# The rows of a bias table read forward: a flipped table copied out to full bands in DRAM

### Which function is being tuned?

```python
i = jnp.arange(Q_BLOCK)[:, None]          # Q_BLOCK = 128
m = jnp.arange(2 * Q_BLOCK)[None, :]
rel = Q_BLOCK + i - m
band = (rel >= 0) & (rel <= w_sub)
bias = rel_bias[relative_bucket(rel * dilation)]   # (32 buckets, 16 heads)
s = jnp.einsum('brhnqd,brhnkd->brhnqk', qb, kk) * scale + bias
s = jnp.where(valid, s, NEG_INF)
```

### What was edited?

The table is made with its distances flipped. Once, after the second row of gains is asked for, GpSimd copies it within DRAM to a new tensor of 16 x 128 x 256 values, in which every head's band is spelled out; it waits for that copy before the next statistics. The band transfers then read this tensor, and the addition reads the band forward.

```diff
@@ shape_constants
-    n = np.maximum(np.arange(3 * P) - (P - 1), 0)
+    n = np.maximum(2 * P - 1 - np.arange(3 * P), 0)
@@ build
-        bands = bass.AP(bias_rows.tensor, bias_rows.offset, [[3 * P, NH], [1, P], [1, 2 * P]])
+        bands = nc.dram_tensor("bands", [NH, P, 2 * P], F32, kind="Internal").ap()
+        ROWS_TO_BANDS = bass.AP(bias_rows.tensor, bias_rows.offset + (P - 1), [[3 * P, NH], [-1, P], [1, 2 * P]])
@@ gpsimd
             load_post(norm_gains[0, 3:4, :])
+            pool.dma_start(bands, ROWS_TO_BANDS).then_inc(bias_stored, 16)
+            pool.wait_ge(bias_stored, 32)
             stats(1)
@@ head_bias
                 pool.tensor_tensor(bias[:, b], mask_b[:, :, :],
-                                   band[:, ::-1].rearrange("p (g s) -> p g s", g=1).broadcast_to([P, NG, 2 * P]),
+                                   band.rearrange("p (g s) -> p g s", g=1).broadcast_to([P, NG, 2 * P]),
                                    ALU.add).then_inc(bias_made, 1)
```

### What does the profiler show before the change?

One profiled execution on the slowest core, in us unless ns is written; L12 is line 12 of the kernel. 1 busy time (PEld: TensorE's weight loads), 2 busy tenths in 40 slices (PEclk: granted clock), 3 DMA queues, 4 the chain that ended last, 5 costly groups with the idle time before them and its releaser, 6 DMA issues.

```text
span 832.7 us, 13244 instructions
## 1 busy us (share of the span) xinstructions
PE 819.3 (98%) x4907; PEld 726.4 (87%) x4907; DVE 495.3 (59%) x644; ACT 382.7 (46%) x485; POOL 60.1 (7%) x74
## 2 busy tenths in 40 slices
PE   8999999999999999999999999999999999999997
PEld 7999977888888888899999999999988888888885
DVE  5888887664645557755454545545545674555553
ACT  6666576444334347544434434443436453434331
POOL 0000003000000001211111111111001100000000
PEclk9999999999999999999999999999999999999999
DMA  7544673865565544754454454446442566545611
GB/s 224 167 129 124 205 227 124 289 217 182 174 223 177 176 127 117 201 164 120 128 164 139 131 156 122 120 126 183 166 139 77 195 236 211 192 159 194 200 52 51
DMA packets 158802, 135.47 MB, mean 163 GB/s; under 512 B 5176, under 2 KB 149168, under 8 KB 158768
## 3 DMA queue, kind: packets, MB, share of 16 engines
q1 hardware_dynamic: 157296, 130.75, 49.9%
q0 software_dynamic: 1376, 4.22, 2.3%
q10 hardware_dynamic: 96, 0.04, 0.0%
HBM read 133.91 MB, written 1.07 MB: 162 GB/s over the span
## 4 chain that ended last, share of the span: by engine, by line
PE 92%; ACT 3%; DVE 2%; DMA 1%; issue 1%; SPq 0%; POOL 0%; DVEq 0%; POOLq 0%; ACTq 0%
PE ps L994 19%; PE ps L996 18%; PE ps L995 18%; PE ps L1000 8%; PE ps L1002 7%; PE ps L1001 7%; PE ps L1258 4%; PE ps L1234 2%; PE ps L1247 2%; PE ps L1232 2%; PE ps L1136 1%; DVE w_lo L641 1%; PE ps L1067 1%; DMA raw<-in_w_qkv_a 1%; ACT w_hi L412 1%; DMA raw<-in_w_kv_b 1%
## 5 line engine op out<-in xcount | busy, mean ns | idle before, releaser
L641 DVE TENSOR_TENSOR w_lo<-raw,w_hi 128x2048 fp32r<-128x2048 f32 (+2 forms) x146 | 292.9, 2022 | 41.3 <-ACT w_hi L412 38.9
L412 ACT ACTIVATE w_hi<-raw 128x2048 fp32r<-128x2048 f32 (+2 forms) x146 | 234.5, 1626 | 51.8 <-PE ps L1002 32.5
L994 PE MATMUL ps<-w_hi,xt 128*128 128x512 f32 x352 | 139.4, 396 | 0.0
L996 PE MATMUL ps<-w_hi,xt 128*128 128x512 f32 x352 | 137.3, 390 | 0.0
L995 PE MATMUL ps<-w_lo,xt 128*128 128x512 f32 x352 | 137.1, 390 | 0.0
L538 ACT ACTIVATE work<-ps,stat 128x256 f32<-128x256 f32 x44 | 20.9, 475 | 205.1 <-PE ps L996 205.1
L1000 PE MATMUL ps<-xt,w_hi 128*128 128x256 f32 x384 | 111.5, 290 | 1.5 <-DVE xt L649 1.5
L1002 PE MATMUL ps<-xt,w_lo 128*128 128x256 f32 x384 | 109.2, 284 | 0.0
L1001 PE MATMUL ps<-xt,w_hi 128*128 128x256 f32 x384 | 109.2, 284 | 0.0
L994 PE MATMUL ps<-w_hi,ot 128*128 128x512 f32 x240 | 94.8, 395 | 0.0
L996 PE MATMUL ps<-w_hi,ot 128*128 128x512 f32 x240 | 93.5, 390 | 0.0
(11 more groups left out here) (121 smaller groups left out, 1146.2 us busy)
## 6 DMA issues: line engine op xcount, KB each, us to landing
raw<-in_w_gate_up SPq DMA_DIRECT2D x88, 512.0 KB, 4.7
raw<-in_w_kv_b SPq DMA_DIRECT2D x96, 256.0 KB, 3.6
raw<-in_w_down SPq DMA_DIRECT2D x22, 1024.0 KB, 4.9
raw<-in_w_qkv_a SPq DMA_DIRECT2D x24, 512.0 KB, 4.8
raw<-in_w_q_b SPq DMA_DIRECT2D x48, 256.0 KB, 3.7
raw<-in_w_o_a SPq DMA_DIRECT2D x4, 1024.0 KB, 5.3
raw<-in_w_o_b SPq DMA_DIRECT2D x4, 1024.0 KB, 5.8
work<-in_norm_gains POOLq DMA_DIRECT2D x4, 512.0 KB, 4.7
```

The source lines that it names most:

```text
L412: act.activation(w_hi[:, s % CUT, 0:size(s)], raw[:, s % RAW, 0:size(s)], ACT.Copy).then_inc(hi_made, 1)
L641: dve.tensor_tensor(w_lo[:, c, 0:n], raw[:, s % RAW, 0:n], w_hi[:, c, 0:n].bitcast(F32), ALU.subtract).then_inc(lo_made, 1)
L994: mm(out, xs[0], ws[0], start=start, stop=False)
L996: return mm(out, xs[1], ws[0], start=False, stop=stop)
```

### How fast was the old version?

| What | Value |
|---|---|
| Time, median of 3 runs | 831.92 us (831.07 to 834.35) |
| The profiled execution: its time, its span | 834.35 us, 832.7 us |
| TensorE busy | 819.3 us, 98% |
| VectorE busy | 495.3 us, 59% |
| ScalarE busy | 382.7 us, 46% |
| GpSimd busy | 60.1 us, 7% |
| DMA | 135.47 MB, mean 163 GB/s |
| Software DMA queue (GpSimd's) | 1376 packets, 4.22 MB, 2.3% of 16 engines |
| The 16 band transfers | 128.0 KB each, 3.6 us to landing |

### Faster or slower?

The kernel now needs 0.57% more time.

The changed kernel took 836.86 us (median of 6 runs, 834.19 to 839.65), the kernel before 832.34 us in the same comparison (median of 6, 831.07 to 835.13). The ratio is 1.0057, with a 95% interval of 1.0035 to 1.0080: slower by about 4.5 us, and outside the stated range of 829.8 to 835.5 us.

The account below looks back on a forecast made before the run. The prediction took TensorE to set the end, with 92% of the last chain. Sum: 831.9 - 0 (additions) + 0 (copy) + 0 to 1 (collision) = 832; predicted 832.0 us, range 829.8 to 835.5.

Parts of the forecast that it names:

- TensorE sets the end and GpSimd doesn't: Whole kernel: TensorE's matmuls make up 92% of the chain that ended last, GpSimd, which the change touches, 0%.
- the forward read is worth nothing at the end: GpSimd's sixteen bias additions, 27.9 us in all, run one to two heads ahead of their reader; claimed effect 0 us.
- the 13 us of GpSimd time named as a possible saving: GpSimd's bias additions and band-transfer waits: about 13 us saved if forward order halved each, none of it at the end.
- the band transfers would stay at 3.6 us: Band transfers feeding the additions: they read 128 rows of 1 KB as before, so 3.6 us was left unchanged.
- the copy takes 10 to 20 us and hides from GpSimd's own work: Copy issued at about 143.6 us: landing near 165 to 185 us, hidden by 130 us before GpSimd's next work; cost 0.
- six cut units: TensorE during the copy: always busy, six cut units ahead, some 5 us each, so a transfer twice as long is absorbed.
- ScalarE's 0.4 us of waiting for transfers: ScalarE between 140 and 200 us: only 0.4 us waiting for a transfer, taken to show that loads wait for buffers.
- the loader's 56.0 us of waiting for VectorE: Weight-load queue: 56.0 us waiting for VectorE in thirteen waits, taken to show that loads wait for buffers.
- the collision costs 0 to 1 us: Copy meeting the weight stream, DMA engines 0.79 to 0.89 busy from 143 to 175 us: 0 to 1 us added.
- The named bad case: Copy takes 40 us of the shared engines, drains the cut units, TensorE stalls some 10 us: 842 us; slower 0.12.

### Why was the prediction wrong?

**The main cause.** The one-time copy of 2 MB within DRAM, issued at 143 us right behind the boundary between the first attention and its SwiGLU, holds up the loading of one weight unit; TensorE then waits 2.73 us for it and loses another 1.7 us at a lower clock, 4.4 us of the 4.5 us measured (836.86 against 832.34 us, ratio 1.0057). (A unit is a block of weights that is loaded and then cut into a high and a low part before TensorE can use it.) The copy alone, added to the kernel before, gave a ratio of 1.0042 (1.0024 to 1.0060). The full change with the copy held back until that one unit is cut, 17 us later, gave 0.9999 (0.9979 to 1.0020).

**That TensorE sets the end and GpSimd doesn't: right.** GpSimd has 0% of the chain in both kernels.

**That the forward read is worth nothing at the end: right.** With that alone changed the ratio was 1.0004 (0.9985 to 1.0023). Even the 13 us of GpSimd time named as a possible saving aren't there: one addition took 1742 ns forward and 1746 backwards. That the band transfers would stay at 3.6 us was wrong, they took 2.4 us, but off the path.

**That the copy takes 10 to 20 us and hides from GpSimd's own work: right, with luck in the working.** It landed 16.4 us after its issue, at 160 us and not at 165 to 185, some 160 us ahead of GpSimd's next work at 319.5 us. The working had it take 19 us of all sixteen engines. It took about 6.8 us of them (56.0% - 11.0% of the 15 us from 145 to 160, an estimate), spread over 16.4 us beside the weights.

**That "six cut units" stand ahead of TensorE, so that a transfer twice as long is absorbed: wrong, and this is the step that failed.** Six is the number of cut buffers, not how many are filled at that moment. From 138 to 143 us the DMA share was 0.00 in the kernel before: ScalarE and VectorE were making the new stream's operand, so few weights were cut, and no transfer ran behind them. TensorE meanwhile used up what lay ready. At 143 us it was working on the first two units of the SwiGLU; of those ahead of it one was cut (at 142.3 us), and the next two were done at 144.9 and 147.5 us. The critical unit, the seventh, was cut at 159.9 us in the kernel before, and TensorE came to it about 3.4 us later. VectorE's cuts and TensorE's first matmuls of the seventh unit and of the tenth, which has the same place in the next step:

```profile
157.62 2.29 DVE L641 TENSOR_TENSOR w_lo<-raw,w_hi 128x2048 fp32r<-128x2048 f32 x1 [3.51 <-ACT w_hi L412]
...
168.58 2.29 DVE L641 TENSOR_TENSOR w_lo<-raw,w_hi 128x2048 fp32r<-128x2048 f32 x1
```

```profile
163.27 0.39 PE L994 MATMUL ps<-w_hi,xt 128*128 128x512 f32 x1
...
180.06 0.39 PE L994 MATMUL ps<-w_hi,xt 128*128 128x512 f32 x1
```

One step later the lead has grown from 3.4 to 9.2 us (180.06 against 170.87). Counted to the 163.1 us at which TensorE ran dry in the changed kernel, whose times there are 0.3 us earlier, the first lead is 3.5 us. The copy pushed the cut back by 6.2 us: 6.2 - 3.5 = 2.7 us of stall. With half the copy at that place the push was 3.3 us, under the slack, and the ratio 0.9993 (0.9973 to 1.0013). In mid-SwiGLU, from 220 us, the whole copy pushed a cut by 1.6 us, far less than the lead, and cost nothing (0.9991, 0.9971 to 1.0012).

**That ScalarE's 0.4 us of waiting for transfers, and the loader's 56.0 us of waiting for VectorE, show room: a misreading.** Both were true and neither measures slack. A wait of 0.4 us says that hardly any transfer came later than ScalarE wanted it; how much later one might have come has to be read from when TensorE needs what is cut from it. The 56.0 us are a sum over 13 waits, and say nothing of the one load that had no room.

**That the collision costs 0 to 1 us: the term that was mis-sized; it measured 4.4.** The share of the DMA engines from 143 to 175 us, 0.79 to 0.89, said that a copy there would delay the loads, but not whether TensorE would notice: with the copy started behind the critical unit the share was 0.98 from 163 to 183 us, and TensorE didn't wait. Between 145 and 160 us the weights moved 2.31 MB instead of 3.87, while GpSimd's queue moved 2.62 MB instead of 0.52 and took 56.0% of the engines' time instead of 11.0%. In the middle of this stretch the split goes with the size of the packets. From 150 to 155 us the two queues moved almost the same number of packets, 370 and 375, but those of the copy carried 1.51 MB / 370 = 4.1 KB and those of the weights 0.38 MB / 375 = 1.0 KB. The Trainium skill, DMA: Bandwidth & Descriptors, section "Queues, rings and completion order", says that an engine serves its queues in turn, one packet at a time. The trace agrees in this stretch, with 370 against 375. When the copy was started behind the critical unit, the weights too came in packets of 4.1 KB from 167 to 171 us, and the queues moved 178 and 179 packets, 0.73 MB each. With only half the copy made the counts from 150 to 155 us were 245 and 719, with the engines as busy, and why they were not one for one there stays open. A copy in small packets was not tried, so how much of the push of 6.2 us it would take away stays open.

**The clock after a stall: a cost that the sum didn't have.** The named bad case (the copy drains the cut units and TensorE stalls) was the right mechanism with the wrong condition: it asked for a copy of 40 us, and 16.4 us sufficed. Its price of some 10 us of stall was too high, 2.73 us measured, and it had no term for the 1.7 us at the lower clock.

### What carries over to other kernels?

Before a transfer is put into a "quiet" stretch, look at when the unit loaded beside it is first used, not at how busy the engines are and not at how many buffers there are: here the lead of the prefetching ring was 3.4 us just behind a stage in which its fillers did other work, and 9.2 us one step later. Look also at the size of the packets: a transfer whose packets are four times those of the loads beside it took four fifths of the bytes. A one-time transfer that is needed only much later should wait on the consumer's progress past that point; here 17 us of delay turned a loss of 0.57% into none. A delay below the lead was free here (3.3 us), and one above it (6.2 us) cost what it was over, with the clock's loss on top.

### What did the runs show of the hardware?

A gap of only 2.73 us in TensorE's work, in the midst of a fully busy stage, was followed by 3.5 us in which matmuls started 0.43 us apart instead of 0.23, the lower of its two clock levels (1.2 instead of 2.4 GHz). The granted clock from 163.2 to 169.2 us was 0.72. With the copy made twice the gaps of 2.4 and 3.5 us were each followed by 1.0 to 1.5 us at the full pace and then by some 3.5 us in which matmuls started 0.43 us apart.

While the whole copy ran, the two DMA queues moved packets nearly one for one, whatever their size: 370 against 375 (4.1 and 1.0 KB) in the changed kernel, 376 against 395 with the copy alone added (151 to 156 us), and 178 against 179 (4.1 KB both) with the copy behind the critical unit. With half the copy it was 245 against 719.

The band transfers, the same 128 KB each, landed in a median of 2.4 us from the spelled-out tensor and 3.6 us from the overlapping rows. This stayed with the source: 2.3 us when the copy was moved, 3.6 us when the copy was made but not read. It is off the path, as nearly all of these transfers are hidden behind GpSimd's wait for VectorE, and why they are faster was not pursued.
